# Stick-breaking attention: one clip and one multiply per step on VectorE instead of two of each

### What does this kernel compute?

```
# A[t,s] = beta[t,s] * prod_{s<j<t} (1 - beta[t,j]),  beta = sigmoid(z)
z = einsum('bhqd,bhkd->bhqk', qblk, k) * scale
log_keep = where(causal, log_sigmoid(-z), 0.0)
suffix = cumsum(log_keep, axis=3, reverse=True) - log_keep
a = where(causal, exp(log_sigmoid(z) + suffix), 0.0)
out = einsum('bhqk,bhkd->bhqd', a, v)
```

### What was edited?

Line A multiplies both keys in one instruction (X is read twice by a broadcast) and stands between F and B; the clip is one instruction for both keys; the counts of the semaphores d_A and d_c follow. F now waits for the whole clip. (In the hunks for TensorE's `o` and ScalarE's `X` only the awaited count of d_A changes.)

```diff
         def o(t):
...
-            e.wait_ge(d_A, 2 * (t + 1))
+            e.wait_ge(d_A, t + 1)
...
         def X(t):
...
-                e.wait_ge(d_A, 2 * (t - 1))
+                e.wait_ge(d_A, t - 1)
...
-        def A(t, b):
+        def A(t):
...
-            E = E2[t % 5][:, b, :, q0:512]
+            E = E2[t % 5][:, :, :, q0:512]
             e.wait_ge(a_X, t + 1)
-            e.tensor_tensor(out=E, in0=E, in1=X2[t % 2][:, :, q0:512], op=ALU.mult).then_inc(d_A, 1)
+            e.tensor_tensor(out=E, in0=E, in1=X2[t % 2][:, :, q0:512].unsqueeze(1)
+                            .to_broadcast([128, 2, 2, 512 - q0]), op=ALU.mult).then_inc(d_A, 1)
 
         def EG(t):
...
-            for b in range(2):
-                e.tensor_scalar(out=E[:, b, :, q0:512], in0=E[:, b, :, q0:512], scalar1=EMAX, scalar2=None,
-                                op0=ALU.min).then_inc(d_c, 1)
+            e.tensor_scalar(out=E[:, :, :, q0:512], in0=E[:, :, :, q0:512], scalar1=EMAX, scalar2=None,
+                            op0=ALU.min).then_inc(d_c, 1)
+            e.wait_ge(d_c, t + 1)
             if J >= 2 * G:
-                e.wait_ge(d_c, 2 * t + 2)
                 ev = E[:, :, :, q0:q0 + 256]
                 e.tensor_tensor(out=ev, in0=ev, in1=sbm[:]...
                 e.wait_ge(d_M, diag_upto[t + 1])
-            else:
-                e.wait_ge(d_c, 2 * t + 1)
             if t:
                 e.wait_ge(d_B, t)
             e.tensor_scalar(out=F2[:, :, q0:512], in0=E[:, 0, :, q0:512], scalar1=1.0, scalar2=None,
                             op0=ALU.add).then_inc(d_F, 1)
-            A(t - 3, 0)
-            e.wait_ge(d_c, 2 * t + 2)
+            A(t - 3)
             e.wait_ge(d_F, t + 1)
             e.tensor_tensor(out=E[:, 1, :, q0:512], in0=F2[:, :, q0:512], in1=E[:, 1, :, q0:512],
                             op=ALU.mult).then_inc(d_B, 1)
-            A(t - 3, 1)
             e.wait_ge(d_B, t + 1)
             if t >= 3:
                 e.wait_ge(p_C, t - 1)
             e.tensor_tensor(out=L2[t % 3][:, :, q0:512], in0=E[:, 0, :, q0:512], in1=E[:, 1, :, q0:512],
                             op=ALU.add).then_inc(d_G, 1)
```

### What did one profiled run look like?

The page is one execution under the profiler, slowest core; times in us unless marked ns, Lnnn a source line. Parts: engine busy times, 40 slices in busy tenths (PEclk is TensorE's granted clock), DMA queues, the critical chain, the costliest instruction groups (busy, mean ns, idle before and its releaser), DMA issues.

```text
span 3063.6 us, 44860 instructions; the slowest of 8 cores (3037.3 to 3063.6 us)
## 1 busy us (share of the span) xinstructions
PE 2446.8 (80%) x13616; PEld 970.6 (32%) x13616; DVE 1877.9 (61%) x3277; ACT 1666.8 (54%) x1885; POOL 339.0 (11%) x428
## 2 busy tenths in 40 slices
PE   4688878867777677767775656899999989899999
PEld 2343333332222222222221111344434434344444
DVE  5877767772999999999999998331313132232311
ACT  5575757652899899989997998211111111111110
POOL 2211111100000000000002000202020212122100
PEclk9899989868899989989997898999999999999999
DMA  7401111001000000000016000748382938373653
GB/s 209 108 29 41 48 35 46 22 12 24 1 1 1 11 1 1 1 11 1 1 26 126 1 1 13 131 85 147 66 162 73 158 84 142 85 129 97 110 104 82
DMA packets 66757, 185.86 MB, mean 61 GB/s; under 512 B 6112, under 2 KB 18400, under 8 KB 66528
## 3 DMA queue, kind: packets, MB, share of 16 engines
q0 software_dynamic: 39200, 110.64, 21.7%
q1 hardware_dynamic: 27328, 72.37, 7.3%
HBM read 268.44 MB, written 20.97 MB: 94 GB/s over the span
## 4 chain that ended last, share of the span: by engine, by line
PE 52%; ACT 21%; issue 12%; DVE 7%; DMA 6%; ACTq 0%; POOLq 0%; DVEq 0%; SPq 0%; POOL 0%
ACT E L688 11%; PE pz L588 10%; PE po L569 4%; DMA ring<-wgu 4%; PE pz L447 4%; PE po L574 4%; PE pc L569 4%; PE pc L574 4%; PE po L303 4%; ACT X L703 3%; PE pz L540 3%; PE pz L338 2%; PE po L477 2%; PE pz L413 1%; PE po L498 1%
## 5 line engine op out<-in xcount | busy, mean ns | idle before, releaser
L688 ACT ACTIVATE E<-pz 128x2048 bf16<-128x2048 f32 (+1 forms) x288 | 513.4, 1783 | 19.0 <-PE po L477 10.6
L891 DVE TENSOR_TENSOR E<-E,X 128x1024 bf16<-128x1024 bf16 (+1 forms) x576 | 380.9, 662 | 0.4 <-ACT X L703 0.4
L694 ACT ACTIVATE L<-L 128x1024 bf16<-128x1024 bf16 (+1 forms) x288 | 291.1, 1011 | 89.6 <-DVE L L922 84.6
L588 PE MATMUL pz<-Wd,actT 128*128 128x512 bf16 x1408 | 306.3, 379 | 1.1 <-DVE actT L994 1.1
L461 PE MATMUL pc<-L,sl 128*128 128x512 bf16 (+1 forms) x512 | 201.1, 393 | 116.4 <-ACT X L703 114.7
L703 ACT ACTIVATE X<-pc 128x1024 bf16<-128x1024 f32 (+1 forms) x288 | 278.5, 967 | 12.3 <-PE pc L463 9.5
L646 ACT ACTIVATE expS<-pz 128x768 bf16<-128x768 f32 (+1 forms) x192 | 178.4, 930 | 180.9 <-PE pz L338 180.4
L899 DVE TENSOR_SCALAR E<-E 128x1024 bf16<-128x1024 bf16 (+1 forms) x576 | 215.3, 416 | 71.7 <-ACT E L688 66.2
L994 DVE TENSOR_TENSOR actT<-po,sg 128x512 bf16<-128x512 f32 x88 | 60.9, 692 | 293.8 <-PE po L574 293.8
L463 PE MATMUL pc<-L,tri 128*128 128x512 bf16 (+1 forms) x576 | 224.1, 400 | 4.1 <-ACT X L703 4.0
L1110 POOL DMA_DIRECT2D ring<-wgu x176 | 95.8, 544 | 1147.3 <-PE pc L574 579.5
(11 more groups left out here) (129 smaller groups left out, 3818.5 us busy)
## 6 DMA issues: line engine op xcount, KB each, us to landing
ring<-wgu POOLq DMA_DIRECT2D x176, 512.0 KB, 5.9
xs<-x SPq DMA_DIRECT2D x32, 512.0 KB, 5.8
cs<-rope SPq DMA_DIRECT2D x32, 512.0 KB, 3.9
xf<-x SPq DMA_DIRECT2D x32, 512.0 KB, 8.5
out<-xf SPq DMA_DIRECT2D x32, 512.0 KB, 2.6
Wp<-w_pairs POOLq DMA_DIRECT2D x8, 768.0 KB, 9.4
Wd<-w_down POOLq DMA_DIRECT2D x2, 2816.0 KB, 41.7
oA_d<-oAt POOLq DMA_DIRECT2D x32, 128.0 KB, 2.2
```

What stands on the lines that cost most here:

```text
L588: ins = e.matmul(banks[ny % 2], lhsT=actT[:, fc, blk(b4)], rhs=Wd[:, fc, ts(half)], start=(fc == 0), stop=(fc == NFC - 1))
L688: e.activation(out=E2[t % 5][:, :, :, q0:512], in_=pz[:, :, :, q0:512], func=AF.Exp).then_inc(a_E, 1)
L694: e.activation(out=L2[t % 3][:, :, q0:512], in_=L2[t % 3][:, :, q0:512], func=AF.Ln, bias=1.0, scale=1.0).then_inc(a_sp, 1)
L891: e.tensor_tensor(out=E, in0=E, in1=X2[t % 2][:, :, q0:512], op=ALU.mult).then_inc(d_A, 1)
```

### How fast was the old version?

| | before |
|---|---|
| median of 3 runs | 3068.79 us |
| runs | 3221.1, 3068.79, 3054.73 us |
| profiled execution, its time / span | 3065.15 / 3063.6 us |
| PE, DVE, ACT busy | 80%, 61%, 54% of the span |
| ACT E L688, full width | x288, mean 1783 ns |
| ACT L L694 / X L703 | x288 each, mean 1011 / 967 ns |
| DVE c L899 / A L891 | x576 each, mean 416 / 662 ns |
| DVE F / B L916 / G L922 | x288 each; B and G mean 662 ns |

### What was expected?

VectorE and ScalarE, both nearly bound, hold each other in the stick-breaking stage; ordinary passes lengthen 0.43 to 0.44 us, half counting: about 55 us, about 58 with VectorE-bound stretches, over 3062. Forecast 3120 us, slower by 1.9%, range 3088 to 3152.

### Did it help?

New time over old: 1.0176, so slower.

With the change the median of five runs is 3113.7 us (3107.83 to 3152.11), against 3068.79 before; the ratio is 1.0176, with a 95% interval of 1.0149 to 1.0203, which reaches past 2%. The profiled execution took 3113.7 us, its span 3112.2 us.

The account below looks back on a forecast made before the run.

Parts of the forecast that it names:

- a loop of VectorE's pass and ScalarE's logarithm and two exponentials: Stick-breaking stage: pass (3.51 us), two hand-offs, L, X and next but one E total 7.47 us over two steps, 3.73 each.
- half of what the pass gains or loses counts: Stick-breaking stage: the loop spans two steps, so 0.22 x 224 + 0.09 x 64, about 55 us; whole where VectorE alone bounds.
- the counter-argument: VectorE's idle time before the clip (about 0.27 us a step) absorbs most of the longer pass; about 3055 us, no chance given.
- The merges save one start each: VectorE's pass: merged multiply 1.16 us in the queue against 1.21, 0.05 saved; clip about 0.73 against 0.76.
- F would come 0.23 us later: VectorE's pass: F waits for the whole clip, starting at 0.73 + 0.17 = 0.90 us after it, against 0.67.
- B to G cost 0.25 more: VectorE's pass: G directly follows B, whose result it reads, instead of a multiply; 0.25 us more.
- the 0.73 estimated: VectorE's merged clip: hardly shortens, about 0.73 us against 0.76 for two.
- 0.43 to 0.44: VectorE's ordinary pass: net lengthening in us; the 64 masked steps lose about 0.18.
- about 58: Total predicted loss in us over the 3062 of undisturbed runs: about 55, more where VectorE alone is the bound.
- under or over 2%: Whole kernel's time: faster by over 2% 0.03, within 2% 0.53, slower by over 2% 0.44.
- A dependent instruction starts 0.11 us after the end of its predecessor, 0.17 with a second wait in front: VectorE, at F and G: both have two waits, so 0.17 us; covered instructions start about 0.08 before the predecessor's end.

### Why was the prediction right?

VectorE's pass over a step is, in order, the clip, F = 1 + E0, the multiply of an older step's E by X (A), B = F x E1 and the sum G = E0 + E1, for whose result ScalarE's logarithm waits.

The main cause: the merged instructions took away the work that used to run between an instruction and the one that reads its result, and VectorE then stands still, 0.17 us in front of F and 0.17 us in front of G, on a path that ScalarE waits for. With both merges but those two dependences taken out, the kernel took 0.9927 of the time of the kernel before, in place of 1.0176. That is 20 us less in the stick-breaking stage, in place of 51 more.

- *The step was said to be a loop of VectorE's pass and ScalarE's logarithm and two exponentials, over two steps, so that half of what the pass gains or loses counts.* The half came out; that the loop is its reason was only argued, since no run changed another term of it. In the mean over all steps and cores, the pass from clip to G grew by 0.33 us with the change (0.39 in the 224 ordinary steps, 0.11 in the 64 masked ones, which gain at the clip and lose at the multiply), 0.14 with the clip merged alone and 0.19 with the multiply merged alone, and shrank by 0.14 without the dependences. The stage per step grew by 0.178, 0.056 and 0.097 and shrank by 0.068: 0.55, 0.40, 0.51 and 0.47 of it.
- *What does not count goes where the counter-argument had it: into VectorE's idle time before the clip.* It fell from 71.7 to 33.5 us. The pass grew by 94 us over the 288 steps; less these 38, 56 remain, and the stage measured 51 (most of the rest is that more clips start a little before the end of the G ahead of them). So the idle time absorbed some of it, not most of it.
- *The merges save one start each.* Right, and visible once the waits are out: 2.68 us from clip to G against 2.82 before.
- *F would come 0.23 us later, and B to G cost 0.25 more.* The second is exact: G starts 0.86 us after its predecessor's start, against 0.61. The first was 0.19: the double clip ran 0.69 us, not the 0.73 estimated. With a multiply that took 1.13 of the queue, not 1.16, that makes 0.38 where 0.43 to 0.44 was forecast, and a stage 51 us longer where about 58 was. That is the mis-sized term; the 3120 us forecast stand against 3113.7. Whether the loss is under or over 2%, on which the forecast was divided, the interval of 1.0149 to 1.0203 leaves open.
- *A dependent instruction starts 0.11 us after the end of its predecessor, 0.17 with a second wait in front.* Both figures are right for F and G: with the second waits moved ahead of earlier instructions the idle time fell to 0.10 to 0.11 us, and the ratio to 1.0093. The reason given is incomplete, and some luck is in it. The instruction from which the 0.11 was read, B in a step that has no multiply yet, has two waits as well. There the met one stands first; ahead of F and of G it stands behind the wait that holds them, and there it costs 0.07 us.

The Trainium skill, page "VectorE: DVE Perf Modes", section "Rules for kernel authors", advises on chained operations: "Minimize op *count*, not sems". Going by the count the change, with 576 VectorE instructions fewer, would have been faster; here it was 1.8% slower, and moving two semaphore waits alone was worth 0.8%, so the measurement decides against that sentence where an instruction waits for its predecessor's result; without such waits the lower count did pay, with 0.9927 of the time of the kernel before. The same page, section "The DRAIN you can't avoid", reports that a semaphore after each of eight copies cost nothing extra. Raising one costs nothing that this trace shows either, since each of these instructions raises one and those that wait for nothing start 0.08 to 0.09 us before the end of the one ahead; it is the waiting that costs, with a start 0.11 or 0.17 us after that end.

TensorE was a possible second cause: from 800 to 1860 us its mean granted clock, a mix of its two levels, was 0.90 of full speed before and 0.88 after. But ScalarE's waits that TensorE ended add up to 20.1 us before (10.6 in front of E, 9.5 in front of X) and 21.2 after (14.0 and 7.2), against 45 us more in front of the logarithm; the clip merged alone lost 16 us at 0.90 to 0.91, and the multiply merged alone lost 28 at 0.88 to 0.89. A small share of the clock in the 51 us was not measured apart. The two merges alone add up to 44 us, the whole is 51. The missing 7 likely arise in steps in which the longer pass leaves VectorE no idle time, so that all of it counts: of the ordinary steps without a copy out of PSUM, the clip followed within 0.2 us of E's end in 71% before, in 62% with either merge alone and in 50% with both. That this makes up the 7 us was only argued.

### What carries over to other kernels?

Before two instructions of an in-order engine are merged, look at what stands between a producer and its reader: an instruction of other data between them hides the completion of the first, and the merge may take away just that. Count the saved start (here 0.05 to 0.08 us) against the uncovered dependence (0.25 us from start to start). In a loop that two engines share, do not expect the whole sum in the time: here about half of it showed, as for a loop that spans two steps. Where a dependence must stay uncovered, let no wait that is long met stand behind the one that holds the instruction; putting it ahead of an earlier instruction is what was measured here.

### What did the runs show of the hardware that was not expected?

Moving a satisfied wait from in front of a held instruction to in front of a covered one was worth 26 us in the stage over 288 steps with two such waits each, 0.09 us per step of the 0.14 by which the pass became shorter: more than the half that was expected. This need not be a matter of waits: with the waits moved the pass was 0.19 us longer than before and the stage 25 us, much as with the multiply merged alone (0.19 and 28 us), so the last stretch of the longer pass, from 0.19 to 0.33 us, costs more than the first. The order of the waits counted: a met wait behind the one that holds the instruction cost 0.07 us, a met one in front of it nothing that the traces show. The double clip ran at 0.69 us for 2048 columns where two of 1024, overlapped, take 0.76.
